# Start of the first projection: four units tile by tile, one modulation pair closer, with columns read from transposes

**Profile.** How to read it: one execution, slowest core, us unless ns; L and a number is a source line. 1 busy time by engine, 2 the same in 40 slices (tenths; PEclk the granted TensorE clock), 3 DMA queues, 4 the chain that set the end, 5 groups by cost and what they waited for, 6 DMA issues and landing times.

```text
span 830.3 us, 17598 instructions
## 1 busy us (share of the span) xinstructions
PE 813.6 (98%) x6572; PEld 761.5 (92%) x6572; DVE 612.8 (74%) x1053; ACT 488.7 (59%) x904; POOL 67.7 (8%) x71
## 2 busy tenths in 40 slices
PE   6999999999999999999999999999999999999997
PEld 3899988999998998999899888999999999999885
DVE  4497876858989766977887879664777997888543
ACT  3444476457589765586566567566556544546444
POOL 1000001400001000304200021000002120000000
PEclk9999999999999999999999999999999999999999
DMA  9989963913553331435554435433545454554521
GB/s 374 394 341 395 388 255 109 355 46 107 197 195 110 103 105 52 152 114 217 178 203 152 153 99 206 152 139 139 181 179 203 158 197 161 194 183 171 203 102 51
DMA packets 22012, 153.85 MB, mean 185 GB/s; under 512 B 2496, under 2 KB 2752, under 8 KB 3904
## 3 DMA queue, kind: packets, MB, share of 16 engines
q1 hardware_dynamic: 20592, 145.69, 48.1%
q0 software_dynamic: 1360, 7.34, 2.4%
HBM read 151.97 MB, written 1.05 MB: 184 GB/s over the span
## 4 chain that ended last, share of the span: by engine, by line
PE 86%; DVE 5%; ACT 3%; DMA 3%; issue 2%; SPq 0%; DVEq 0%; ACTq 0%
PE ps L405 41%; PE ps L1280 7%; PE ps L508 7%; PE ps L478 4%; DVE w_lo L1979 3%; PE ps L439 2%; PE ps L845 2%; DMA raw<-in_mixed 2%; PE ps L448 2%; PE ps L470 1%; PE ps L1176 1%; ACT w_hi L1321 1%; PE ps L666 1%; PE ps L696 1%; PE ps L582 1%
## 5 line engine op out<-in xcount | busy, mean ns | idle before, releaser
L1979 DVE TENSOR_TENSOR w_lo<-raw,w_hi 128x1024 fp32r<-128x1024 f32 x230 | 285.2, 1246 | 83.9 <-ACT w_hi L1321 82.8
L1321 ACT CAST w_hi<-raw 128x1024 fp32r<-128x1024 f32 (+1 forms) x230 | 239.8, 1050 | 165.3 <-PE ps L405 53.7
L405 PE MATMUL ps<-in_hi,w_hi 128*128 128x256 f32 x1120 | 160.5, 286 | 0.4 <-DVE w_lo L1979 0.4
L405 PE MATMUL ps<-in_lo,w_hi 128*128 128x256 f32 x1120 | 157.2, 283 | 0.0
L405 PE MATMUL ps<-in_hi,w_lo 128*128 128x256 f32 x1120 | 157.2, 283 | 0.0
L405 PEld LDWEIGHTS ps<-in_hi,w_hi 128*128 128x128 f32 x1120 | 144.3, 191 | 3.8 <-issue 3.3
L405 PEld LDWEIGHTS ps<-in_hi,w_lo 128*128 128x128 f32 x1120 | 144.5, 192 | 0.0
L405 PEld LDWEIGHTS ps<-in_lo,w_hi 128*128 128x128 f32 x1120 | 144.4, 192 | 0.0
L2245 DVE SCALAR_TENSOR_TENSOR proj<-work,params,proj 128x256 f32 (+1 forms) x72 | 35.7, 495 | 7.9 <-ACT proj L1541 1.8
L2057 DVE SCALAR_TENSOR_TENSOR work<-raw,cs,work 128x1024 f32 x24 | 30.8, 1285 | 5.8 <-DVE w_lo L1979 3.4
L1280 PE MATMUL ps<-w_hi,in_hi 128*128 128x512 f32 x88 | 34.4, 391 | 0.4 <-DVE w_lo L1979 0.4
(11 more groups left out here) (447 smaller groups left out, 1357.3 us busy)
## 6 DMA issues: line engine op xcount, KB each, us to landing
raw<-in_mixed SPq DMA_DIRECT2D x24, 1024.0 KB, 7.0
raw<-in_ffn_up SPq DMA_DIRECT2D x22, 1024.0 KB, 4.8
raw<-in_gdn_in SPq DMA_DIRECT2D x16, 1024.0 KB, 4.8
raw<-in_w_in SPq DMA_DIRECT2D x16, 1024.0 KB, 4.8
raw<-in_merge SPq DMA_DIRECT2D x12, 1024.0 KB, 4.8
raw<-in_ffn_down SPq DMA_DIRECT2D x11, 1024.0 KB, 4.8
raw<-in_branch SPq DMA_DIRECT2D x6, 1024.0 KB, 4.9
raw<-in_moba_out SPq DMA_DIRECT2D x4, 1024.0 KB, 6.5
```

Source lines behind the costliest of these rows:

```text
L405: mm = pe.matmul(half(u if bank is None else bank, 0), w[:, u, k * P:(k + 1) * P], a[:, base + k, :], start=(n == 0 and k == 0), stop=(n = ...
L1321: act.copy(w_hi[:, u, :], src).then_inc(hi_done, 1)
L1979: dve.tensor_tensor(w_lo[:, u, :], src, w_hi[:, u, :].bitcast(F32), ALU.subtract).then_inc(lo_done, 1)
```

**Starting point.**

| what | us |
|---|---|
| median of 3 runs | 831.5 (831.04 to 832.52) |
| the profiled execution | 832.08 |
| its span | 830.3 |
| TensorE busy in it | 813.6 (98%) |
| VectorE busy | 612.8 (74%) |
| ScalarE busy | 488.7 (59%) |

**Task.**

```python
cs = jax.nn.silu(c)
mod = cs @ ada_w[i] + ada_b[i]
shift, scale, gate = jnp.split(mod, 3, axis=-1)
h = x * (1.0 + scale[:, None, :]) + shift[:, None, :]
...
proj = h @ w_in          # moba_branch: (256 x 1024) @ (1024 x 4096)
...
x = layer_norm(DEEPNORM_ALPHA * x + gate[:, None, :] * y, ln_g[i], ln_b[i])
```

**Patch.** The first four units are multiplied tile by tile, and tile k now stands behind pair k+1 (tile 0 behind the first fillers, before the products of pair 1). `unit(3)` as a whole is gone. The turning of rows into columns is a transpose through the identity, which leaves all row strips; VectorE sums the four strips in a reduction and then adds the bias. The identity is loaded ahead of the rest of the constants. ScalarE casts a tile of h before it copies the rows of the next pair. Two of the first fillers are gone, and three new ones stand before the last tile, in bank 4.

```diff
--- before.py
+++ after.py
@@ -47,7 +47,7 @@
 FT = FF // P
 UNIT = 8
 FFN_IN = FT - KT
-WARM = 11
+WARM = 9
 MEM_IN = FT - KT
 GROUP = 4
 PAIR = 2
@@ -308,6 +308,7 @@
     def _(sp):
 
         sp.dma_start(params[:], io["params"]).then_inc(sem("params_in"), 16)
+        sp.dma_start(ident, io["consts"][:, 0:P]).then_inc(sem("params_in"), 16)
 
         def load(g, src, i=None):
 
@@ -365,7 +366,7 @@
                 for c in range(RAW):
                     load(12 + c, io["mixed"][bass.ds(i * RAW + (2 + c), 1)].rearrange("a p n -> (a p) n"), i)
             if start == 0:
-                sp.dma_start(consts[:], io["consts"]).then_inc(sem("consts_in"), 16)
+                sp.dma_start(consts[:, P:NCONST], io["consts"][:, P:NCONST]).then_inc(sem("consts_in"), 16)
                 sp.wait_ge(*after("in0_lo", KT))
                 sp.dma_start(gdn_wg, io["gdn_wg"]).then_inc(sem("gate_w_in"), 16)
                 sp.dma_start(ml_wg, io["ml_wg"]).then_inc(sem("gate_w_in"), 16)
@@ -673,46 +674,43 @@
             if p >= 2:
                 pe.wait_ge(sem("mod_tile"), p - 1)
             for c in range(2):
-                mm = pe.matmul(ps[:, 6 + p % 2, c:c + 1], ada_rows[p % 2][:, c * P:(c + 1) * P], one,
-                               start=True, stop=True)
+                mm = pe.transpose(half(6 + p % 2, 0)[:, c * P:(c + 1) * P], ada_rows[p % 2][:, c * P:(c + 1) * P], ident)
             mm.then_inc(sem("ada_columns"), 1)
 
         def start_tile(k):
 
             last = k == KT - 1
             pe.wait_ge(*after("in0_hi", k + 1))
-            for u in range(3):
+            for u in range(GROUP):
+                if k == 0:
+                    pe.wait_ge(lo_done, u + 1)
                 pe.matmul(half(u, 0), w_hi[:, u, k * P:(k + 1) * P], in_hi[:, k, :], start=(k == 0), stop=False)
                 pe.matmul(half(u, 0), w_lo[:, u, k * P:(k + 1) * P], in_hi[:, k, :], start=False, stop=False)
             pe.wait_ge(*after("in0_lo", k + 1))
-            for u in range(3):
+            for u in range(GROUP):
                 mm = pe.matmul(half(u, 0), w_hi[:, u, k * P:(k + 1) * P], in_lo[:, k, :], start=False, stop=last)
                 if last:
                     mm.then_inc(unit_done, 1)
 
         pe.wait_ge(sem("cs_wide"), 1)
-        def warm(n):
+        def warm(n, bank=7):
             for _ in range(n):
-                pe.matmul(ps[0:32, 7, S:2 * S], cs_wide[:, 0, :], flat(cs_wide), start=True, stop=True)
+                pe.matmul(ps[0:32, bank, S:2 * S], cs_wide[:, 0, :], flat(cs_wide), start=True, stop=True)
 
         ada_products(0)
+        pe.wait_ge(sem("params_in"), 32)
         ada_columns(0)
         warm(WARM)
+        start_tile(0)
         ada_products(1)
         warm(2)
         ada_columns(1)
-        ada_products(2)
-        pe.wait_ge(lo_done, 3)
-        start_tile(0)
-        ada_columns(2)
-        for p in range(3, KT):
+        for p in range(2, KT):
             ada_products(p)
-            start_tile(p - 2)
+            start_tile(p - 1)
             ada_columns(p)
-        start_tile(KT - 2)
+        warm(3, 4)
         start_tile(KT - 1)
-        pe.wait_ge(lo_done, 4)
-        unit(3)
         project("moba_in", None, first_group=1, groups=5)
 
         def moba_values(n):
@@ -1373,7 +1371,7 @@
             return small[:, 1, 15:16] if eps == LN_EPS else small[:, 1, 14:15]
 
         act.sem_inc(taken, GROUP)
-        act.wait_ge(*after("params_in", 16))
+        act.wait_ge(*after("params_in", 32))
         act.activation(cs[:], param("c", 0, 8), ACT.Silu).then_inc(sem("cs_ready"), 1)
         act.wait_ge(*after("cs_ready", 1))
         def copy_rows(k):
@@ -1387,10 +1385,10 @@
         for n in range(GROUP):
             high("moba_in", n)
         for k in range(KT):
+            act.wait_ge(*after("h0", k + 1))
+            act.copy(in_hi[:, k, :], first_h[:, k, :]).then_inc(sem("in0_hi"), 1)
             if k + 1 < KT:
                 copy_rows(k + 1)
-            act.wait_ge(*after("h0", k + 1))
-            act.copy(in_hi[:, k, :], first_h[:, k, :]).then_inc(sem("in0_hi"), 1)
             act.activation(x_t[:, k, :], x_t[:, k, :], ACT.Copy, scale=ALPHA).then_inc(sem("x_alpha"), 1)
         project("moba_in", plain(proj), groups=6)
 
@@ -2010,7 +2008,7 @@
         link(dve.memset(small[:, 1, 12:13], 1.0))
         link(dve.memset(cs_wide, 0.0))
         dve.sem_inc(sem("conv_free"), GROUP)
-        dve.wait_ge(*after("params_in", 16))
+        dve.wait_ge(*after("params_in", 32))
         scale_b = param("ada_b", KT, KT)
         link(dve.tensor_scalar(scale_b, scale_b, 1.0, None, ALU.add))
         dve.wait_ge(*after("cs_ready", 1))
@@ -2033,10 +2031,14 @@
         pair_of = lambda v: v.rearrange("p (a b) -> p a b", a=2)
         for k in range(KT):
             dve.wait_ge(sem("ada_rows"), k + 1)
+            dve.wait_ge(lo_done, GROUP + PAIR * k)
             dve.sem_inc(lo_done, PAIR)
             dve.wait_ge(sem("ada_columns"), k + 1)
-            dve.tensor_tensor(pair_of(mod[:, 0, 0:2 * KT])[:, :, k:k + 1], pair_of(ps[:, 6 + k % 2, 0:2]),
-                              pair_of(param("ada_b", 0, 2 * KT))[:, :, k:k + 1], ALU.add).then_inc(sem("mod_tile"), 1)
+            tile = pair_of(mod[:, 0, 0:2 * KT])[:, :, k:k + 1]
+            link(dve.tensor_reduce(tile.rearrange("p a b -> p (a b)"),
+                                   half(6 + k % 2, 0).rearrange("p (c q r) -> p c q r", c=2, q=4)[:, :, :, 0], X, ALU.add))
+            dve.tensor_tensor(tile, tile, pair_of(param("ada_b", 0, 2 * KT))[:, :, k:k + 1], ALU.add
+                              ).then_inc(sem("mod_tile"), 1)
             dve.wait_ge(sem("mod_tile"), k + 1)
             if k == 0:
                 dve.wait_ge(*after("x_in", 16))
```

**Forecast.** TensorE was taken to bound the kernel, gapless from 20 us on. First unit of tile 7 at 41.6 us against 38.0, group 1 about 3.2 us later, the end taking nearly all: 831.5 + 3.1 = 834.6 us, range 832.0 to 837.2.

**Effect.** Run time went up by 0.9%.

The changed kernel takes 839.05 us (838.45 to 839.16), beside 831.59 us of the kernel before: 7.46 us more, a ratio of 1.009 with a 95% interval of 1.0075 to 1.0105. The profiled execution took 839.16 us, its span is 837.4 us (830.3 before). TensorE's busy time is nearly the same (814.4 us, 813.6 before); what grew is the time in which it waits, and the time in which it works at half clock.

A forecast was written before the change was run, and what follows sets the result against it.

The forecast's parts named there:

- The round: From one pair's columns to the next: TensorE waits about 0.35 us per tile, a round costs 3.2 us.
- The bare wait at group 1: Before group 1, eviction, cast and low part lie bare without unit 3, which covered 2.88 us; group 1 starts 3.2 us later.
- If the bare wait at group 1 lowers the clock, it is 837: Variant for the wait before group 1: a lowered clock gives 837 us in place of 834.6; no chance of its own given.
- The second column step still ends near 20.1 us: At the start: two fillers fewer free at most 1.4 us, tile 0 costs 1.44 us, so this step's end stays.
- A round costs 3.2 us: From pair to pair at the beginning: 1.35 + 1.44 + 0.4 (columns) = 3.2 us; six rounds end at 39.2.
- The last tile's first unit: Tile 7, after six rounds: waits 1.35 us more, first unit done after 1.1 us, at 41.6 us against 38.0 before.
- the end took nearly all of it: Behind group 1 and its DMA slots TensorE is dense, so the end takes nearly all: 831.5 + 3.1 = 834.6 us.
- no stage behind the first projection took up more: Against the strongest other side: pair stage starts 1.5 us earlier, a DMA-fed stage takes up the rest, 831.0 us; faster 0.14.

**Why the prediction was right in its direction and too small in its size.**

The kernel became slower by 7.46 us (831.59 to 839.05), and the forecast was 3.1 us slower (834.6), with 837.2 as the upper end of its range. **The main cause is two waits of TensorE that the change lays bare, and the low clock behind the second.** TensorE waits for each tile of h, because a tile now stands only one product step behind its columns: 2.9 us in six waits, and 1.4 us more before the last tile, which filler products take up. And it waits 2.49 us for the weights of group 1, because unit 3 no longer covers their preparation, and then loses 1.3 us at half clock. With the old distance (and its fillers) put back alone the loss fell to 2.6 us, with unit 3 put back alone to 3.1 us, with both put back to 0.15 us (ratio 1.0001, 0.9992 to 1.001), while the transposes, the reduction and the early identity stayed in.

**So the mechanism was right, and what failed is the size of the sum.** It left the low clock out (1.3 us), put the second column step 1.4 us too early and the first round 0.9 us too short, took 0.2 us too little for the last tile, and rounded 3.6 us down to 3.1.

- **The round was right.** A round is the way from one pair's columns to the next pair's. Forecast was a wait of 0.35 us per tile and 3.2 us a round, since the chain of columns, reduction, addition, h and cast is longer than the products beside it. Measured: 0.34 us and 3.25 us; the reduction added 0.20 us.
- **The bare wait at group 1 was right.** Forecast was that the cast and low part of group 1 would stand uncovered; TensorE waited 2.49 us there.
- **"If the bare wait at group 1 lowers the clock, it is 837" stood as a variant and not in the sum**, and no reason was given for leaving it out. After 1.9 us of idling the granted clock fell to 0.51 (1.2 GHz), and the first unit took 4.20 us in place of 2.88, 1.3 us more, where the variant had put 2.4. The Trainium skill, "TensorE: Matmul & The Clock Gate", Part 1, names these two rates, for a busy and an idle TensorE; the trace agrees, with 0.51 granted from 46.8 to 50.3 us. With fillers in that wait the clock stayed at 1.00 and the unit took 2.96 us; the loss was 1.5 us smaller by the medians, with intervals that overlap.
- **"The second column step still ends near 20.1 us" failed**: it ended at 21.54. The forecast took tile 0 to move into time that two dropped fillers set free, 1.4 us. But fewer fillers can't bring tile 0 forward by themselves: it needs its own cast, which ended at 17.57 us, together with the last of the fillers (17.58), and stands behind the low parts of four units on VectorE (11.40 to 16.17 us), the reduction, the addition and h. With fillers added in the wait at group 1 the first fillers happened to end at 16.31 us, and TensorE still waited 1.05 us for that cast. Tile 0 came 9.78 to 9.80 us after the first products in all four profiles with this beginning, so a later start goes straight through; and the first products started at 7.84 us in place of 6.57. These 1.27 us are most of the 1.43, and the forecast had no term for them. In the kernel before, where fillers stand between, loading the identity early changed nothing (ratio 1.0005, 0.9996 to 1.0014). How much of the later start is the identity stays open: SyncE issues the first weights at 1.67 us in place of 1.20, but with the identity loaded from GpSimd's queue, and that issue at 1.20 again, the start was 7.33 us, and each kernel has one profile.
- **"A round costs 3.2 us" failed for the first of the six**: it took 4.1. h of tile 1 runs beside a fill by GpSimd and took 1.24 us in place of 0.41. It took 1.28 us in the kernel before as well, where a distance of two pairs hid it; with two pairs put back it took 1.25 us and cost no wait. The Trainium skill, "SBUF — State Buffer", section "Who interferes with whom", says that a tensor_scalar of VectorE, which this is, can run in a mode with two ports, and that such an instruction and one of GpSimd then block each other for a whole instruction. The trace fits: h ends 0.14 to 0.16 us behind the fill in all eight profiles. No trace shows the mode, and no run moved the fill, so the link itself is argued.
- **The last tile's first unit came 1.33 us after its start** in place of 1.1, and the sum was rounded down: its own 41.6 against 38.0 is 3.6 us, and 3.1 went into the time.

Added up: 3.6 us by the forecast's own terms, and about 2.95 us by which the first unit was done later than thought (44.57 against 41.6), put group 1 6.49 us later; the clock makes it 7.8 at its second unit. The spans differ by 7.1: some 0.7 us come back later, of which 0.4 is a wait for a low part in the kernel before that the changed kernel doesn't have. So the end took nearly all of it, as forecast, and no stage behind the first projection took up more.

**What to carry to other kernels.**

Before work is moved nearer to what produces it, add up the whole chain from producer to consumer over all engines and compare it with the work that stands between them: here 1.34 us of chain from columns to tile met 1.0 us of products, and every round paid 0.34 us. A piece of work that looks like a leftover (a whole unit between two phases) may be the cover of a hand-over; with unit 3 kept, the next group's weights cost no wait. A piece of work moved into time filled with filler products starts when its own inputs are there, and not when the fillers end: here tile 0 waited for its cast. And slack hides slow single operations: those that ran slow before without harm are the first to look for in the old trace.

**What the runs showed of the hardware.**

In each of the three kernels where TensorE waited 2.49 us at group 1, after some 24 us in which no wait was longer than 1.2 us, its granted clock fell to half at the end of that wait or just behind it; in the changed kernel it was back at 1.00 at 50.3 us, after 2.9 us of products at half clock. With fillers in the wait it stayed at 1.00. The start of the first products, which wait for the first 1 MB to land, was 6.57 us in the one profile without an early identity, 7.33 us with it on GpSimd's queue, and 7.18, 7.35, 7.58, 7.64, 7.84 and 8.82 us in the profiles of the kernels that load these 64 KB ahead of it. It was later in all of them, by 0.6 to 2.3 us, but the six differ by 1.6 us among themselves, and how far the start varies from run to run of one kernel wasn't measured. Turning two sets of 128 columns by a transpose took 0.31 us of TensorE per pair, the product with a column of ones 0.43 us, but with one more reduction of 0.17 us on VectorE behind it, and the early identity, the whole kernel was no faster for it.
